# Merging the preparation of the keys with the query projections, and reading the second expert matrix by whole chunks

### What is the reference?

```python
def mla_q(cq, q_norm, w_uq):
    q = (rmsnorm(cq, q_norm) @ w_uq).reshape(B, L, 4, 128 + 64)
    return q[..., :128], q[..., 128:]

def mla_kv(ckv, kv_norm, w_ukv):
    kv = (rmsnorm(ckv, kv_norm) @ w_ukv).reshape(B, L, 4, 128 + 128)
    return kv[..., :128], kv[..., 128:]

def even_mixer(...):
    ...
    gq, gk, gv, gzf, gzb, gr, cq, ckv, kr = split_columns(hx @ w_in)
    ...
    qnx, qrx = mla_q(cq, q_norm, w_uq)              # cq: 2048 x 256
    qrx = apply_axial_rope(qrx, cos, sin)
    krx = apply_axial_rope(kr, cos, sin)            # kr: 2048 x 64
    a_x = mla_attend(qnx, qrx, keys of context and latents, values of both)
    y_x = concatenate([gla_finish(o_x, gr, gla_norm), a_x]) @ w_o

def moe_swiglu(t, w_router, w1, w3, w2):
    ...
    h = silu(ragged_dot(xs, w1, sizes)) * ragged_dot(xs, w3, sizes)
    y = ragged_dot(h, w2, sizes) * gates            # w2: 8 experts, 3584 x 1024
```

### What does the change do?

The two functions become one, `mla`, with one set of buffers. Six key tiles (`AHEAD`) are turned first, then the folded weights are made, and the remaining twelve tiles are turned between the query products of blocks 0 to 2. All banks for turned keys are now 6 and 7, one bank per tile for all its four turns, so the query products keep two banks in place of four for the latent part. The key tiles' input buffers lie in the second half of `PT`, the expert pieces' input buffers in `cqT`; so the pieces' first load waits for the last query product. Pieces are whole chunks of one megabyte, 112 in number, one load each, in a ring of two in place of three. The result tile `MX` has two buffers.

```diff
-def mla_prepare(nc, proj_d, ..., ckvT, krT, ckv, cqT):
-    ...
-def mla_attend(nc, w_uqT, w_uq_rope, w_ukT, w_ukv, rope_feat, ident_d, ckvT, krT, ckv, cqT, mix_d, w2_d, wt_d):
+def mla(nc, proj_d, q_norm, kv_norm, rope_tok, w_uqT, w_uq_rope, w_ukT, w_ukv, rope_feat, ident_d, mix_d, w2_d, wt_d):
+    XR = 4
+    AHEAD = NC + 4
...
-    RING = 3
-    HB = BANK // 2
+    RING = 2
     FC = w2_d.shape[1] // (2 * P)
-    PIECES = NE * FC * 2
+    PIECES = NE * FC
     PER_T = PIECES // NT
...
-        MX = m.sbuf("mx", [P, HEADS * DV])
+        MX = m.sbuf("mx", [P, 2, HEADS * DV])
-        BR = m.sbuf("br", [P, RING, 2, 2, HB])
-        BT = m.sbuf("bt", [P, RING, 4, HB])
+        BT = m.sbuf("bt", [P, RING, 4, BANK])
+        BR = cqT[:, :, :].rearrange("p k n -> p (k n)")[:, 0:RING * 4 * BANK].rearrange(...)
+        early = PT[:, 1].rearrange("p k h n -> p (k h n)")
+        X = early[:, 0:XR * WX].rearrange("p (s n) -> p s n", s=XR)
...
         @block.sync
         def _(sp):
+            def load_x(n):
+                if n >= XR:
+                    sp.wait_ge(ready, n - XR + 1)
+                    sp.wait_ge(squared, 2 * (n - XR + 1))
+                sp.dma_start(X[:, n % XR], rows(proj_d[:, COL_CQ:D_IN], n)).then_inc(x_in[n % XR], 16)
+            load_x(0)
+            (ident, G, qn)
+            load_x(1)
+            sp.dma_start(RT[:, :], rope_tok...).then_inc(rt_in, 16)
+            for n in range(2, XR):
+                load_x(n)
             (WUT, WKT, WUR, RF, WV)
+            for n in range(XR, NA):
+                load_x(n)
...
             def load_piece(i):
                 if i >= RING:
                     sp.wait_ge(bt_made, 4 * (i - RING + 1))
-                for h in range(2):
-                    sp.dma_start(BR[:, i % RING, h], w2v[i // 2, i % 2, :, h]).then_inc(b_in[i % RING], 16)
+                sp.dma_start(BR[:, i % RING]..., w2v[i]).then_inc(b_in[i % RING], 16)
+            sp.wait_ge(qp_done, NB * HEADS)
...
                 sp.wait_ge(av_out, (t + 1) * HEADS)
-                sp.dma_start(rows(mix_d[:, HEADS * DV:2 * HEADS * DV], t), MX[:, :]).then_inc(m_out, 16)
+                sp.dma_start(rows(mix_d[:, HEADS * DV:2 * HEADS * DV], t), MX[:, t % 2]).then_inc(m_out[t % 2], 16)
...
         @block.tensor
         def _(pe):
+            def turn_keys(n):
+                s = n % 2
+                pe.wait_ge(ready, n + 1)
+                if n >= 2:
+                    pe.wait_ge(out_a, n - 1)
+                    pe.wait_ge(out_v, n - 1)
+                (four transposes into ps[:, 6 + s])
...
             def rope_query(r):
+                if r % 2 == 0:
+                    pe.wait_ge(out_a, AHEAD + 4 * b)
...
             def latent_query(n):
-                if n >= 4:
-                    pe.wait_ge(qp_out, n - 3)
+                if n >= 2:
+                    pe.wait_ge(qp_out, n - 1)
...
+            for n in range(AHEAD):
+                turn_keys(n)
+            query_weights()
+            pe.wait_ge(const_in, 48)
             for b in range(NB):
                 rope_query(2 * b)
+                next_keys(b, 0)
+                latent_query(b * HEADS)
+                next_keys(b, 1)
                 rope_query(2 * b + 1)
-                for h in range(HEADS):
-                    latent_query(b * HEADS + h)
+                latent_query(b * HEADS + 1)
+                next_keys(b, 2)
+                latent_query(b * HEADS + 2)
+                next_keys(b, 3)
+                latent_query(b * HEADS + 3)
...
         @block.scalar
+            def take_keys(n):
+                if n + 2 < NA:
+                    square(n + 2)
+                act.wait_ge(tr_done, n + 1)
+                (three copies out of ps[:, 6 + n % 2]; the last raises out_a)
...
+            for b in range(NB):
+                next_keys(b, 0)
+                take_query(b * HEADS)
+                next_keys(b, 1)
+                take_query(b * HEADS + 1)
+                next_keys(b, 2)
+                take_query(b * HEADS + 2)
+                next_keys(b, 3)
+                take_query(b * HEADS + 3)
...
         @block.vector
+            def take_keys(n):
+                if n + 1 < NA:
+                    normalise(n + 1)
+                dve.wait_ge(out_a, n + 1)
+                nc.vector.tensor_copy(ckvT[:, n * P:(n + 1) * P], ps[:, 6 + n % 2, 2 * P:3 * P]).then_inc(out_v, 1)
...
+            for b in range(NB):
+                rotate(2 * b)
+                next_keys(b, 0)
+                next_keys(b, 1)
+                rotate(2 * b + 1)
+                next_keys(b, 2)
+                next_keys(b, 3)
```

More of the change, by code:

```diff
@@ L989, in _ @@
             pool.wait_ge(cleared, 16 * n_clear * len(clear))
-def mla_prepare(nc, proj_d, q_norm, kv_norm, rope_tok, ident_d, ckvT, krT, ckv, cqT):
-    W = D_IN - COL_CQ
+def mla(nc, proj_d, q_norm, kv_norm, rope_tok, w_uqT, w_uq_rope, w_ukT, w_ukv, rope_feat, ident_d, mix_d, w2_d, wt_d):
+    WX = D_IN - COL_CQ
     KV, KR = COL_CKV - COL_CQ, COL_KR - COL_CQ
[L995 to L1111, removed]
@@ L1131, in mla_attend @@
         m = Memory(nc, ctx, "ma")
+        ckvT, krT, ckv = m.sbuf("ckvT", [P, NA * P]), m.sbuf("krT", [P, NA * P]), m.sbuf("ckv", [P, NA, P])
+        cqT = m.sbuf("cqT", [P, 2, NA * P])
+        R = m.sbuf("r", [P, 2, 2, ROPE])
+        RD = m.sbuf("rd", [P, 2, 2, ROPE])
+        G = m.sbuf("g", [P, KVR])
+        qn = m.sbuf("qn", [P, 2])
+        norms = m.sbuf("norms", [P, NA, 6])
+        eps = m.sbuf("eps", [P, 1])
         WUT = m.sbuf("wut", [P, HEADS, QR])
@@ L1152, in mla_attend @@
         QS = PM[:, 1, 0:2 * BANK].rearrange("p (s n) -> p s n", s=2)
+        BR = cqT[:, :, :].rearrange("p k n -> p (k n)")[:, 0:RING * 4 * BANK].rearrange("p (s h c n) -> p s h c n", s=RING, h=2, c=2)
+        early = PT[:, 1].rearrange("p k h n -> p (k h n)")
+        X = early[:, 0:XR * WX].rearrange("p (s n) -> p s n", s=XR)
+        RT = early[:, XR * WX:XR * WX + NA * 2 * ROPE].rearrange("p (t a n) -> p t a n", t=NA, a=2)
+        N = early[:, XR * WX + NA * 2 * ROPE:XR * WX + NA * 2 * ROPE + 2 * QR].rearrange("p (s n) -> p s n", s=2)
+        junk = PM[:, 0, 2 * BANK:2 * BANK + QR]
+        junk2 = PM[:, 1, 2 * BANK:2 * BANK + KVR]
         psO = ps[:, 7]
+        first_in, rt_in, eps_set = m.sem("first_in"), m.sem("rt_in"), m.sem("eps_set")
+        x_in = [m.sem(f"x_in{s}") for s in range(XR)]
+        squared, rooted, inverted, parts = (m.sem(n) for n in ("squared", "rooted", "inverted", "parts"))
+        ready, tr_done, out_a, out_v = (m.sem(n) for n in ("ready", "tr_done", "out_a", "out_v"))
         key_in, const_in = m.sem("key_in"), m.sem("const_in")
@@ L1170, in mla_attend @@
         av_out = m.sem("av_out")
-        m_out = m.sem("m_out")
+        m_out = [m.sem(f"m_out{s}") for s in range(2)]
         b_in = [m.sem(f"b_in{s}") for s in range(RING)]
@@ L1179, in _ @@
         def _(sp):
+            def load_x(n):
[4 more added lines that the diff above has]
+            load_x(0)
+            sp.dma_start(ident[:, :], ident_d).then_inc(first_in, 16)
+            sp.dma_start(G[:, :], kv_norm.to_broadcast([P, KVR])).then_inc(first_in, 16)
+            sp.dma_start(qn[:, :], q_norm).then_inc(first_in, 16)
+            load_x(1)
+            sp.dma_start(RT[:, :], rope_tok.rearrange("(t p) a n -> p t a n", p=P)).then_inc(rt_in, 16)
+            for n in range(2, XR):
+                load_x(n)
             sp.dma_start(WUT[:, :, :], w_uqT).then_inc(key_in, 16)
@@ L1184, in _ @@
             sp.dma_start(WV[:, :], w_ukv.rearrange("c (h n) -> c h n", h=HEADS)[:, :, NOPE:NOPE + DV]).then_inc(const_in, 16)
-            sp.dma_start(ident[:, :], ident_d).then_inc(const_in, 16)
+            for n in range(XR, NA):
+                load_x(n)
             for r in range(NROPE):
@@ L1191, in _ @@
                 sp.dma_start(QRA[0:ROPE, 2 * i + 1, tok], QRA[ROPE:P, 2 * i + 1, tok]).then_inc(qr_both, 16)
-            w2v = w2_d.rearrange("e (f h p) (c z n) -> (e f) z p h c n", p=P, h=2, c=2, z=2)
-            wtv = wt_d.rearrange("e f p q (z n) -> (e f) z p q n", z=2)
+            w2v = w2_d.rearrange("e (f h p) n -> (e f) p h n", p=P, h=2)
+            wtv = wt_d.rearrange("e f p q n -> (e f) p q n")
             def load_piece(i):
@@ L1197, in load_piece @@
                     sp.wait_ge(bt_made, 4 * (i - RING + 1))
-                for h in range(2):
-                    sp.dma_start(BR[:, i % RING, h], w2v[i // 2, i % 2, :, h]).then_inc(b_in[i % RING], 16)
+                sp.dma_start(BR[:, i % RING].rearrange("p h c n -> p h (c n)"), w2v[i]).then_inc(b_in[i % RING], 16)
+            sp.wait_ge(qp_done, NB * HEADS)
             for i in range(RING):
@@ L1205, in _ @@
                     sp.wait_ge(bt_made, 4 * (i + 1))
-                    sp.dma_start(wtv[i // 2, i % 2], BT[:, i % RING]).then_inc(bt_stored[i % RING], 16)
+                    sp.dma_start(wtv[i], BT[:, i % RING]).then_inc(bt_stored[i % RING], 16)
```

(139 more changed lines are left out.)

### What did one profiled run look like?

The page is one execution under the profiler, slowest core; times in us unless marked ns, Lnnn a source line. Parts: engine busy times, 40 slices in busy tenths (PEclk is TensorE's granted clock), DMA queues, the critical chain, the costliest instruction groups (busy, mean ns, idle before and its releaser), DMA issues. The chain is left out here.

```text
span 8870.8 us, 123488 instructions
## 1 busy us (share of the span) xinstructions
PE 8349.9 (94%) x42674; PEld 6061.8 (68%) x42674; DVE 4035.7 (45%) x8857; ACT 1535.0 (17%) x3768; POOL 3859.3 (44%) x4119
## 2 busy tenths in 40 slices
PE   9975899989999999989899999999999999999994
PEld 4444566646767776735777787777877777777773
DVE  2336455523343334354455555555454444444445
ACT  1124323321011101023222122211101000000002
POOL 0011377713334333201566666665555444444434
PEclk9987899999999999998999999999999999999997
DMA  5312599954555553223666666665565444444435
GB/s 233 135 54 70 166 294 304 296 180 177 191 199 206 186 205 109 83 75 123 229 235 227 227 222 228 234 216 204 201 209 196 160 172 162 173 171 164 154 128 229
DMA packets 969507, 1647.02 MB, mean 186 GB/s; under 512 B 44386, under 2 KB 776466, under 8 KB 936806
## 3 DMA queue, kind: packets, MB, share of 16 engines
q1 hardware_dynamic: 913484, 1429.62, 46.8%
q0 software_dynamic: 55584, 211.54, 6.1%
HBM read 1284.08 MB, written 354.83 MB: 185 GB/s over the span
## 5 line engine op out<-in xcount | busy, mean ns | idle before, releaser
L2878 PE MATMUL ex_ps<-ex_xt,ex_w 128*128 x6272 | 964.0, 297 | 34.0 <-issue 34.0
L2878 PE MATMUL ex_ps<-ex_tx,ex_w 128*128 x6272 | 952.5, 295 | 23.9 <-DVE ex_tmp L3123 23.9
L2878 PEld LDWEIGHTS ex_ps<-ex_xt,ex_w 128*128 128x128 f32 x6272 | 871.9, 192 | 128.0 <-issue 127.8
L3176 DVE TENSOR_TENSOR ex_ym<-ex_ps,ex_ym 128x512 f32<-128x512 f32 x1176 | 811.0, 690 | 236.8 <-PE ex_ps L2934 236.8
L2878 PE MATMUL ex_ps<-ex_tx,ex_sm 128*128 x6272 | 894.0, 296 | 5.6 <-DVE ex_tx L3078 5.6
L2878 PEld LDWEIGHTS ex_ps<-ex_tx,ex_w 128*128 128x128 f32 x6272 | 863.9, 191 | 36.2 <-DVE ex_tmp L3123 33.4
L2878 PEld LDWEIGHTS ex_ps<-ex_tx,ex_sm 128*128 128x128 f32 x6272 | 854.1, 193 | 6.1 <-issue 5.9
L2785 POOL TENSOR_TENSOR ex_sa<-ex_a 128x128 f32<-128x128 f32 x182 | 82.8, 455 | 1689.0 <-DVE ex_a L3115 1689.0
L976 POOL TENSOR_TENSOR de_big<-de_wr 128x512 f32<-128x512 f32 x88 | 111.3, 1264 | 1265.8 <-PE de_ps L646 1006.1
L694 PE MATMUL de_ps<-de_w,de_big 128*128 128x512 f32 x1408 | 619.2, 596 | 24.5 <-DVE de_big L911 24.5
L2770 POOL TENSOR_TENSOR ex_sm<-ex_w 128x512 f32<-128x512 f32 x394 | 501.0, 1272 | 167.8 <-PE ex_ps L2878 142.2
(11 more groups left out here) (428 smaller groups left out, 13536.5 us busy)
## 6 DMA issues: line engine op xcount, KB each, us to landing
ex_w<-in_o_w SPq DMA_DIRECT2D x594, 1024.0 KB, 5.0
ex_wt<-wt SPq DMA_DIRECT2D x198, 1024.0 KB, 6.9
ma_br<-in_o_w SPq DMA_DIRECT2D x448, 256.0 KB, 4.7
wt<-ma_bt SPq DMA_DIRECT2D x224, 512.0 KB, 4.8
de_wr<-in_e_w SPq DMA_DIRECT2D x88, 1024.0 KB, 5.4
xs<-de_zero POOLq DMA_DIRECT2D x136, 512.0 KB, 4.6
ys<-de_zero POOLq DMA_DIRECT2D x136, 512.0 KB, 5.4
en_ch<-in_w_mod SPq DMA_DIRECT2D x48, 1024.0 KB, 5.4
```

What stands on the lines that cost most here:

```text
L2878: last = nc.tensor.matmul(PS[:, bank, 0:h], left[:, k], right[k], start=start and k == 0, stop=k == HK - 1, skip_group_check=not start)
L3176: nc.vector.tensor_tensor(out, new, out, ALU.add).then_inc(y_added[t], 1)
```

### How fast was the old version?

| what | value |
|---|---|
| median of three runs | 8874.16 us |
| lowest and highest | 8874.16 and 8885.39 us |
| the profiled execution's own time | 8872.64 us |
| its span | 8870.8 us |
| mean granted TensorE clock | 0.968 |
| TensorE busy | 8349.9 us, 94% of the span |
| VectorE busy | 4035.7 us, 45% |
| GpSimd busy | 3859.3 us, 44% |
| ScalarE busy | 1535.0 us, 17% |
| read and written in HBM | 1284.08 MB and 354.83 MB |

### What was expected?

TensorE was taken as fully busy inside the attention, so only the front before it and the tail after could move: 9 + 1.5, or 10.5 us off 8874.2, gives 8864 us, range 8853 to 8872.

### Did it help?

Change in run time: -0.25%.

The changed kernel took 8850.6 us (median of 9 runs, 8847.8 to 8862.9), against 8874.2 us before (median of 9 runs). The ratio is 0.9975, with a 95% interval of 0.9965 to 0.9986: 22 us faster, between 12 and 31.

What follows compares the result with a forecast made beforehand.

Steps and rivals of the forecast that it cites:

- the term of 9 us for the front of the stage: Way from 873 us to the attention's first product: the attention begins about 9 us earlier, near 980 us.
- Inside the attention nothing: Attention: TensorE is busy for all of each 200 us at full clock, so lighter GpSimd and DMA work gives nothing.
- Query products 24 us earlier: Front: six tiles end near 903 us, folded weights near 906, 24 us earlier; fifth tile's input behind constants, about 896.
- Twelve tiles between the products cost 15 us: Query products of three blocks: four tiles each, 7 us of TensorE in all, plus 8 us of waits for VectorE.
- The low clock at the start of the query products: Start of the query products: 3 us more before, where the clock was low, beside 6.9 us for each half block.
- The tail 1 to 2 us: After the attention's last product: five whole pieces remain in place of eleven half pieces, 1 to 2 us gained.
- The way in which the time could have turned: Pieces' queue: over 7.1 us a piece, it falls behind the attention, to some 8890 us; chance of slower 0.05.
- The chance of 0.17 for a gain over 17.7 us: Whole kernel: the chance given to being faster by over 0.2%, below 8856.4 us.

### Why the prediction missed

The forecast was 10.5 us off, 8864 us, with a range of 8853 to 8872; 8850.6 us was measured. The direction was right and most of the mechanism held. The step that failed is the term of 9 us for the front of the stage: it measured 14.8 us, and the largest single part of the difference, 2.4 us, is a stretch of low clock that the prediction kept and the change took away. By the stage alone, 16.7 us in the traces, the time would lie within the range. What carried it out of there are 6.35 us behind the stage, which the sum had at nothing.

**What the gain is.** The main cause is the front of the stage. From the first turned key tile to the first product of the attention it was 104.5 us before and 89.7 after, 14.8 us less. With the merge alone and the pieces as before it is 89.9 us and the kernel 14 us (6 to 23) faster; with the whole chunks alone it is 103.8 us and the ratio is 0.9999 (0.9989 to 1.0009). The front's gain has two halves of like size. With the stages merged and still all 18 tiles turned first it is 97.1 us, so merging is worth 7.35 us and turning twelve tiles between the query products 7.4 us. Such a tile takes 0.64 us of TensorE, at a granted clock of 1.00, where it took 1.11 us ahead of the products, at 0.50.

**Inside the attention nothing (right).** TensorE is busy for all of the 200 us from 1200 to 1400 us, before and after, though GpSimd's work in the attention fell by 67 us and the DMA share from 0.89 to 0.80. The attention as a whole is 1.3 us shorter, 810.34 us in place of 811.66, with TensorE busy 1.3 us less for the same 3,712 products. In its first unit the granted clock fell in both, for longer before (0.56 in the mean of 1000 to 1005 us) than after (0.79 in the mean of 985 to 990). In the five other traces it took 808.7 to 811.7 us, and the longest of them has the change's whole chunks, so it is no gain of the change.

**Query products 24 us earlier (right, 26.3 measured).** The barrier and the loads behind it had held TensorE from the last tile at 916.4 us to the first query product at 930.4. The prediction saw that the fifth tile's input would now queue behind the constants, and put it at 896 us. It was there at 894.4 us, when ScalarE's wait for it ended. The pause of TensorE is there, 6.71 us, and the tile is turned at 897.9. With the two tiles' loads issued ahead of the large constants it is 0.81 us, which shows the queue as its cause. In the Trainium skill, "DMA: Bandwidth & Descriptors", section "Queues, rings and completion order", descriptors on each DMA engine are consumed in ring order; by that rule, too, the tile waits behind the constants, and these traces agree, 6.71 against 0.81 us.

**Twelve tiles between the products cost 15 us (right, 14.4 measured at full clock).** The query products alone take 55.1 us at full clock, and 69.5 with the tiles between them. TensorE is busy 7.7 us more, and 6.3 us are waits for VectorE (8 were forecast), of which the largest, near 2 us, comes once a block, at the tile behind the rotation of the queries.

**The low clock at the start of the query products (the step that failed, with the front's 9 us that rest on it).** The prediction counted the 58 us that the query products took before, with the "3 us more at the start, where the clock was low", and kept those 3 us. Before, TensorE stood still from 926 to 930.4 us, waiting for constants; the granted clock, 0.67 in the mean of 920 to 930 us, was 0.50 (1.2 GHz) from 930 to 935, and it ran its first 16 products in 9.99 us where later ones take 7.03. After, the sixth tile, the folded weights and the query products follow each other without a pause, and the granted clock is 0.85 from 904 to 908 us and 1.00 after it: the first eight products take 4.17 us in place of 3.60, and 2.4 us of the penalty are gone. Merging does not only take a wait away, it also takes away the slow products behind the wait. With all tiles turned first, where nothing holds the products back either, they ran at 1.00 from the start and took 55.1 us in place of 58.05. Of the other 3.4 us that the front brought over the 9, 1.9 are the earlier start above (904.1 us in place of 906), 0.6 the twelve tiles, which cost 14.4 us and not 15, and the rest is rounding in the forecast and short gaps.

The clock by slices of time (the third figure from the end), after:

```profile
900.00:904.00 4.00, 4.00 (x20) 4.00 (x20) 1.71 (x9) 2.54 (x11) 0.00 (x0) 0.50 0.41 115
904.00:908.00 4.00, 4.00 (x10) 1.82 (x9) 0.00 (x0) 1.76 (x7) 0.00 (x0) 0.85 0.00 0
920.00:930.00 10.00, 8.55 (x25) 3.66 (x24) 5.24 (x20) 6.46 (x27) 0.00 (x0) 1.00 0.16 47
```

and before:

```profile
920.00:930.00 10.00, 3.78 (x16) 3.48 (x16) 0.00 (x0) 1.19 (x2) 0.00 (x0) 0.67 0.94 348
930.00:935.00 5.00, 4.62 (x6) 2.04 (x7) 0.00 (x0) 0.00 (x0) 0.00 (x0) 0.50 0.00 0
935.00:940.00 5.00, 5.00 (x12) 2.19 (x11) 2.66 (x4) 0.00 (x0) 0.00 (x0) 0.88 0.00 0
```

**The tail 1 to 2 us (0.7 measured, and not shown to come from the pieces).** The forecast rested on fewer and larger pieces behind the attention's end. From the stage's last product group to the dense layer's first it is 22.0 us after and 22.7 before. With the stages merged and the pieces as before it is 21.9, and the other four traces gave 20.7 to 21.5, so 0.7 us is within what the traces differ by. The way in which the time could have turned, a ring of two that takes over 7.1 us a piece and falls behind the attention, did not come. At 15 stores of a query tile's result the queue of the pieces stood waiting for the attention, 151.5 us in all (135.5 before), so it was ahead of the attention at each of them. At the attention's start four pieces in a row of the changed kernel, in the queue's timeline, take 25.24 us, 6.3 us each.

```profile
983.75 0.36 SPq L1120 DMA_DIRECT2D wt<-ma_bt  x1
...
988.76 0.36 SPq L1120 DMA_DIRECT2D wt<-ma_bt  x1
...
996.38 0.36 SPq L1120 DMA_DIRECT2D wt<-ma_bt  x1
...
1001.53 0.36 SPq L1120 DMA_DIRECT2D wt<-ma_bt  x1
...
1008.99 0.36 SPq L1120 DMA_DIRECT2D wt<-ma_bt  x1
```

**What the sum left out.** The stage accounts for 16.7 us between the two first traces, 14.8 in the front, 1.3 in the attention's first unit and 0.7 in the tail; the spans differ by 23.0. The other 6.35 us lie after the dense layer's start, and that way is between 7041 and 7052 us long in seven traces, and kernels with the merged stage lie at 7041 as well as at 7049: 7048.1 before, 7041.7 and 7043.6 in two traces of the changed kernel, 7046.4 with the merge alone, 7051.9 with the chunks alone, 7041.1 with all tiles first, 7048.6 with the two loads ahead. On that way TensorE makes the same 35,746 products in both first traces and is busy with them for 6749.6 us before and 6742.0 after: it is neither less work nor less waiting, the same products ran faster. In all seven traces the length goes with this busy time, from 7041.1 us with 6741.9 busy to 7051.9 us with 6751.8. Most of it, 3.8 us, lies in the experts' stage. At the turn from one group of experts' work to the next TensorE stands idle for 2.7 to 3.6 us, and the granted clock falls behind this pause in some places and not in others. The same two places in the experts' stage, before:

```profile
7165.00:7185.00 20.00, 16.55 (x88) 13.05 (x87) 4.14 (x10) 1.33 (x4) 4.62 (x4) 0.83 0.49 172
7537.00:7557.00 20.00, 16.96 (x89) 13.45 (x88) 4.35 (x10) 1.33 (x4) 4.77 (x5) 0.83 0.49 174
...
7173.61 2.71 PE L2878 MATMUL ex_ps<-ex_xt,ex_w 128*128 x8 [3.45 <-issue]
7176.11 4.04 PE L2878 MATMUL ex_ps<-ex_tx,ex_sm 128*128 x16
```

and after:

```profile
7147.00:7167.00 20.00, 16.43 (x100) 12.29 (x99) 5.14 (x11) 2.00 (x6) 7.13 (x7) 1.00 0.53 187
7519.00:7539.00 20.00, 16.98 (x116) 14.34 (x115) 4.45 (x12) 2.00 (x6) 7.61 (x7) 1.00 0.51 180
...
7156.76 1.46 PE L2908 MATMUL ex_ps<-ex_xt,ex_w 128*128 x8 [3.57 <-issue]
7158.05 2.55 PE L2908 MATMUL ex_ps<-ex_tx,ex_sm 128*128 x16
```

Nearly equal pauses, 3.45 and 3.57 us, and behind them the same 24 products take 2.7 us longer in one trace than in the other. The later part of the experts' stage has eight such pauses in every trace. Where the clock fell behind all eight, the experts' stage took 4492.9 (before), 4494.3, 4494.4 and 4494.2 us (merge alone, chunks alone, loads ahead); where it fell behind six, not always the same ones, 4489.1 and 4489.6 (the changed kernel twice) and 4487.5 us (all tiles first). Kernels with the merged stage stand on both sides, and so it is scatter that a merged stage doesn't remove. But both kernels without it are on the long side, and seven traces can't tell whether the change makes the short case more frequent: that stays open. In the Trainium skill, "TensorE: Matmul & The Clock Gate", section "What's actually happening", the gate does not start anew with a kernel, and the number of slow products at a kernel's start varies from run to run. By that rule equal pauses may end either way, and these traces, with 3.45 and 3.57 us, agree.

So 14.8 us of gain are shown, all in the front of the stage, and 2.0 us more of the stage's 16.7 are no larger than what traces differ by. The rest of the measured 22 us (12 to 31) is within the interval. The 19 executions of the changed kernel in two sets lie 20.6 us below the 53 of the kernel before in the mean (18 to 23, an estimate from the scatter of the single times), so some 4 us beyond the stage's 16.7 (1 to 7) may be lasting, and where they would come from stays open. The chance of 0.17 for a gain over 17.7 us was too low for a front whose parts each had a microsecond or two of doubt, and a range whose lower end was 21 us off left nothing for the scatter outside the stage.

### What carries over to other kernels?

Price a wait by what it takes away and by what it does to the products behind it: removing 11 us of barrier and loads also saved 2.4 to 3 us of products at the lower clock. When two stages are merged, look at the order of the one queue that carries both stages' loads, since half of a saved wait can come back as a small load behind a large constant (6.7 us here). And before a gain below 0.3% of a long kernel is put down to a change, cut the traces at fixed events and see how much of it lies in the stage.

### What did the runs show of the hardware that was not expected?

Pauses of TensorE of 2.7 to 3.6 us at the same place of the program were followed by the lower clock in some traces and not in others, 3.45 against 3.57 us at one of them, at 2.7 us of slower products there; in the experts' stage, 4.49 ms long, the traces with six such places and those with eight differ by 3 to 7 us. The attention's first unit has the same trait, 3.0 us between two traces with equal work, and so had the query products: behind the same wait of 1.97 us the clock stayed at 1.00 in one kernel and fell to 0.85 in the mean of 8 us in another. The pieces' bytes in loads of 1 MB, which took 7.3 us to land where loads of a quarter of that took 4.7, brought the DMA engines' share in the attention from 0.89 at 289 GB/s to 0.80 at 291; with the pieces alone changed it was 0.80 at 292, and with the stages alone merged 0.89 at 291.
